# Attention value products in pairs, a channel norm in the merge, and other reorderings in a four-mixer decoder kernel

## The edit

- Attention: the value products of two steps are issued one after the other, behind every second step, and ScalarE copies their two results one after the other.
- Half 0: the channel norm of block 1 moves from the query stretch to the merge; its squares are made behind the queries; GpSimd does its centring in place of VectorE; the first four merge units go (0, 0), (1, 0), (0, 1), (1, 1) as (j, b).
- Half 0: the first short convolution of tile 1 is issued between convolution taps; its copies stand ahead of the convolution's; the convolution's taps are cut into other pieces (the first sixteen taps of block 0 into fours with two norm parts behind each, where they were twos with one).
- Half 3: the roots of half 2's final norm move behind the first two queries, their banks are held until the fourth, and the final multiplies stand later among the queries and gates.
- The order in which weights and inputs are requested at the start is the same in both files.

```diff
--- before.py
+++ after.py
@@ -470,6 +470,11 @@
 
+    def units(H):
+
+        order = [(j, b) for j in range(8) for b in range(2)]
+        return [(0, 0), (1, 0), (0, 1), (1, 1)] + order[4:] if H == 0 else order
+
     FIN = ((6, 7), (4, 5), (0, 1), (2, 3))
@@ -669,7 +674,8 @@
         def attend(H, s):
-            if 0 <= s - 2 < 16:
+            if s % 2 and s > 1:
+                weighted(H, s - 3)
                 weighted(H, s - 2)
@@ -766,7 +772,7 @@
         def norm_out(H, i, n):
-            p = bank(take(("ny", H, i), ("ny_ln", H, i)), (n,))
+            p = bank(take(("ny", H, i), ("ny_ln", H, i), H == 2), (n,))
             pe.wait_ge(*ev("yp_a" if H == 2 else "ny_a", H, i))
@@ -788,9 +794,10 @@
             glu(0, 3, 0)
-            for k in range(8):
-                conv(0, 2 * k, 2)
+            for k in range(0, 8, 2):
+                conv(0, 2 * k, 4)
                 norm1_part(1, k)
+                norm1_part(1, k + 1)
             conv(0, 16, 4)
@@ -800,18 +807,19 @@
             glu(0, 3, 1)
-            short(0, 0, 1, ((1, 0, 5), (1, 5, 5)))
-            conv(1, 10, 5)
+            short(0, 0, 1, ((1, 0, 4), (1, 4, 4)))
+            conv(1, 8, 4)
             keys(0, 0)
-            conv(1, 15, 4)
+            conv(1, 12, 4)
             values(0, 0)
-            conv(1, 19, 4)
             keys(0, 1)
+            conv(1, 16, 4)
             keys_turn(0, 0)
-            conv(1, 23, 4)
             values(0, 1)
-            conv(1, 27, 4)
             keys_turn(0, 1)
+            table1(0)
+            short(0, 1, 0, ((1, 20, 4), (1, 24, 4)))
+            conv(1, 28, 3)
 
@@ -827,22 +835,18 @@
                 keys_turn(H, 1)
-            else:
-                table1(0)
-                short(0, 1, 0)
             for i in range(12):
                 if 0 <= i + AHEAD[H] < 8:
                     gate_u(H, i + AHEAD[H])
                 if i < 8:
                     query(H, i)
-                if H == 0 and i == 1:
-                    channel_norm_mean(0, 1)
                 if 0 < i < 8:
                     query_turn(H, i - 1)
-                if H == 0 and i == 2:
-                    channel_norm_square(0, 1)
                 if H == 0 and i == 3:
                     short(0, 1, 1)
+                if H == 3 and i == 3:
+                    banks.release(("ny", 2, 0))
+                    banks.release(("ny", 2, 1))
                 if H and i in (3, 6):
@@ -862,11 +866,12 @@
             short(H, 3, 1)
-            for j in range(8):
-                for b in range(2):
-                    for ni in range(3):
-                        merge(H, j, b, ni)
-                    attend(H, 2 * j + b + 1)
+            if H == 0:
+                channel_norm(0, 1)
+            for u, (j, b) in enumerate(units(H)):
+                for ni in range(3):
+                    merge(H, j, b, ni)
+                attend(H, u + 1)
 
@@ -1086,7 +1091,7 @@
         def channel_mean(H, b):
             ac.wait_ge(*ev("cl_1", H, b))
-            m = fresh(("cl", H, b), ("cl_c", H, b, 3))
+            m = fresh(("cl", H, b), ("cl_pc" if H == 0 and b else "cl_c", H, b, 3))
             ac.activation(out=m, in_=bank(banks.at(("cl_1", H, b))), func=AF.Identity, scale=1.0 / 512).then_inc(*done("cl_mean", H, b))
@@ -1202,12 +1207,10 @@
             values(0, 1)
+            short_copy(0, 1, 0)
+            short_tap(0, 1, 0)
             for c in range(4):
                 conv_out(c, 1)
-            short_copy(0, 1, 0)
-            for c in range(4):
-                channel_square(0, 1, c)
-            short_tap(0, 1, 0)
 
@@ -1216,28 +1219,20 @@
                 key(H, 0)
-                if H == 3:
-                    ny_root(2, 0)
                 values(H, 0)
                 key(H, 1)
-                if H == 3:
-                    ny_root(2, 1)
                 values(H, 1)
             for i in range(12):
-                if H == 0 and i == 4:
-                    query(0, 4)
-                    channel_out(0, 1)
-                    query(0, 5)
                 if 0 <= i + AHEAD[H] < 8:
                     gate_u(H, i + AHEAD[H])
-                if i < 8 and (H or i not in (4, 5)):
+                if i < 8:
                     query(H, i)
-                if H == 0 and i == 1:
-                    channel_mean(0, 1)
+                if H == 0 and i > 7:
+                    channel_square(0, 1, i - 8)
+                if H == 3 and i < 2:
+                    ny_root(2, i)
                 if H == 0 and i == 3:
-                    short_copy(0, 1, 1)
-                    channel_root(0, 1)
-                    short_tap(0, 1, 1)
+                    short(0, 1, 1)
                 if H and i in (3, 6):
@@ -1252,23 +1247,30 @@
             short(H, 3, 1)
-            for u in range(16):
-                j, b = divmod(u, 2)
+            if H == 0:
+                channel_mean(0, 1)
+            for u, (j, b) in enumerate(units(H)):
                 if u:
                     soft(H, u, 0)
                 merge(H, j, b, 0)
+                if H == 0 and u == 0:
+                    channel_root(0, 1)
                 if u:
                     soft(H, u, 1)
                 merge(H, j, b, 1)
                 merge(H, j, b, 2)
-                if u:
+                if u % 2 == 0 and u:
+                    attended(H, u - 2)
                     attended(H, u - 1)
                 turned(H, u)
+                if H == 0 and u == 1:
+                    channel_out(0, 1)
 
         def tail(H):
             more = H + 1 < NP
             merge_last(H, 0, 0)
             merge_last(H, 0, 1)
+            attended(H, 14)
             attended(H, 15)
@@ -1720,10 +1722,8 @@
                 ct = centred[c]
-                if b:
-                    ve.wait_ge(*ev("cl_y", 0, 0, c))
                 if c == 3:
-                    ve.wait_ge(*ev("cl_var", 0, b))
+                    ve.wait_ge(*ev("cl_var", 0, 0))
             tt(ct, yC[:, c, cols(b)], FA[fa.at(("cl", H, b))], ALU.subtract).then_inc(*done("cl_c", H, b, c))
@@ -1736,16 +1736,17 @@
             tt(sq, mean, mean, ALU.mult).then_inc(*done("cl_m", H, b))
-            for c in range(3):
+            for c in range(3 if H or b == 0 else 0):
                 channel_sub(H, b, c)
             ve.wait_ge(*ev("cl_2", H, b))
             ve.wait_ge(*ev("cl_m", H, b))
             stt(rs[b], bank(banks.at(("cl_2", H, b))), 1.0 / 512, sq, ALU.mult, ALU.subtract).then_inc(*done("cl_var", H, b))
-            channel_sub(H, b, 3)
+            if H or b == 0:
+                channel_sub(H, b, 3)
 
         def channel_scale(H, b):
             ve.wait_ge(*ev("cl_rs", H, b))
-            ve.wait_ge(*ev("cl_c", H, b, 3))
+            ve.wait_ge(*ev("cl_pc" if H == 0 and b else "cl_c", H, b, 3))
             for c in range(4):
@@ -1821,18 +1822,14 @@
                 key_c(0, 1)
+                offsets(0)
+            key_put(H, 0)
+            if H:
+                key_c(H, 1)
+            if H == 0:
+                short(0, 1, 0)
                 for r in range(2):
                     fill_queries(0, r)
-                offsets(0)
-            key_put(H, 0)
-            if H == 3:
-                final_pair(0, FIN[0])
-            if H:
-                key_c(H, 1)
-            if H == 3:
-                final_pair(1, FIN[0])
-            if H == 0:
-                short(0, 1, 0)
             query_a(H, 0)
@@ -1840,17 +1837,12 @@
                 query_c(H, i - 1)
-                if H == 0 and i == 1:
-                    channel_mean(0, 1)
                 if H == 0 and i == 3:
-                    short_edge(0, 1, 1)
-                    short_mul(0, 1, 1)
-                    short_keep(0, 1, 1)
-                    channel_scale(0, 1)
-                    short_taps(0, 1, 1)
-                    short_out(0, 1, 1)
-                if H == 3 and i in (2, 3, 6, 7):
-                    final_pair(i % 2, FIN[1 + i // 6])
+                    short(0, 1, 1)
+                if H == 3 and i in (1, 2):
+                    final_pair(i - 1, FIN[0])
+                if H == 3 and i in (4, 5):
+                    final_pair(i - 4, FIN[1])
                 if H and i in (3, 6):
@@ -1860,6 +1852,8 @@
                 gate_stats(H, ti)
+                if H == 3 and ti in (3, 5):
+                    final_pair(ti // 4, FIN[2])
             mix(H, 0, 0)
@@ -1872,12 +1866,15 @@
             short(H, 3, 1)
-            for u in range(16):
-                j, b = divmod(u, 2)
+            if H == 0:
+                channel_mean(0, 1)
+            for u, (j, b) in enumerate(units(H)):
                 if u:
                     soft_max(H, u)
                 merge(H, j, b, 0)
                 soft_scale(H, u)
+                if H == 0 and u == 1:
+                    channel_scale(0, 1)
                 if H == 3 and 0 < u < 3:
@@ -2175,6 +2172,14 @@
 
+        def channel_sub(c):
+            if c == 0:
+                po.wait_ge(*ev("cl_mean", 0, 1))
```

(31 more changed lines are left out.)

## The program it belongs to

```python
def conformer_conv(z, w_dw, b_dw, ln_g, ln_b):
    a, gate = jnp.split(z, 2, axis=-1)
    y = a * jax.nn.sigmoid(gate)
    y = causal_depthwise_conv(y, w_dw) + b_dw          # 31 taps
    y = layernorm(y, ln_g, ln_b)                       # the channel norm
    return jax.nn.silu(y)
...
    # sliding_window_attention: 128 queries against 256 keys, per head
    scores = jnp.einsum('bnqhgd,bnkhd->bnhgqk', qb, kb).astype(jnp.float32) * (HEAD_DIM ** -0.5)
    scores = jnp.where(valid[None, :, None, None], scores, -jnp.inf)
    m = jnp.maximum(jnp.max(scores, axis=-1, keepdims=True), sink)
    p = jnp.exp(scores - m)
    probs = (p / (jnp.sum(p, axis=-1, keepdims=True) + jnp.exp(sink - m))).astype(v.dtype)
    out = jnp.einsum('bnhgqk,bnkhd->bnqhgd', probs, vb)
...
    for l in range(DEPTH):
        xn = rmsnorm(x, norm_mix[l])
        z_a, z_b, q, k, v, z_d, z_g = jnp.split(xn @ w_in[l], PROJ_SPLITS, axis=-1)
        y_a = spatial_gating(jax.nn.gelu(z_a, approximate=False), sg_ln_g[l], sg_ln_b[l], sg_w[l], sg_b[l])
        y_b = conformer_conv(z_b, cv_w[l], cv_b[l], cv_ln_g[l], cv_ln_b[l])
        y_c = sliding_window_attention(rotary(q), rotary(k), v, attn_sinks[l])
        y_d = short_gated_conv(z_d, sc_w[l])
        branch = jnp.einsum('nbsc,ncd->nbsd', jnp.stack([y_a, y_b, y_c, y_d]), w_branch[l])
        gates = jax.nn.sigmoid(z_g.reshape(b, s, N_BRANCH, D_MODEL))
        x = x + jnp.einsum('bsnd,nbsd->bsd', gates, branch) @ w_out[l]
        hn = rmsnorm(x, norm_ffn[l])
        gate, up = jnp.split(hn @ w_gate_up[l], 2, axis=-1)
        x = x + (jax.nn.silu(gate) * up) @ w_down[l]
    return rmsnorm(x, norm_final)
```

## Baseline

| | before |
|---|---|
| time, median of 3 runs | 2343.14 us (2342.93 to 2343.9) |
| profiled execution | 2341.67 us, span 2340.4 us |
| spans of the 8 cores | 2337.5 to 2340.4 us |
| TensorE matmul busy | 2299.5 us (98%) |
| TensorE weight load busy | 1082.9 us (46%) |
| VectorE / ScalarE / GpSimd busy | 1526.8 / 857.7 / 512.2 us |
| chain that ended last | PE 95%, DVE 2%, issue 1%, DMA 1%, ACT 1% |

### One profiled run, no edit

One profiled execution on the slowest core, in us unless ns is written; L12 is line 12 of the kernel. 1 busy time (PEld: TensorE's weight loads), 2 busy tenths in 40 slices (PEclk: granted clock), 3 DMA queues, 4 the chain that ended last, 5 costly groups with the idle time before them and its releaser, 6 DMA issues.

```text
span 2340.4 us, 38920 instructions; the slowest of 8 cores (2337.5 to 2340.4 us)
## 1 busy us (share of the span) xinstructions
PE 2299.5 (98%) x12698; PEld 1082.9 (46%) x12698; DVE 1526.8 (65%) x2541; ACT 857.7 (37%) x1785; POOL 512.2 (22%) x558
## 2 busy tenths in 40 slices
PE   6999999999999999999999999999999999999998
PEld 3444444444444444444444444444444444444445
DVE  3676547999557555999945654699975775453224
ACT  3454545222144554411133555431115445432112
POOL 1143332000124334100102433400013333320000
PEclk9999999999999999999999999999999999999999
DMA  7333377343554347543354435843335543564333
GB/s 166 63 60 69 57 173 146 72 79 61 126 104 82 55 84 194 113 84 69 80 127 81 76 68 120 179 90 72 67 69 99 110 84 66 104 136 81 67 63 97
DMA packets 54963, 221.99 MB, mean 95 GB/s; under 512 B 5360, under 2 KB 12144, under 8 KB 44272
## 3 DMA queue, kind: packets, MB, share of 16 engines
q0 software_dynamic: 27072, 163.85, 39.4%
q1 hardware_dynamic: 27408, 55.48, 7.5%
q10 hardware_dynamic: 288, 0.17, 0.0%
HBM read 366.55 MB, written 16.78 MB: 164 GB/s over the span
## 4 chain that ended last, share of the span: by engine, by line
PE 95%; DVE 2%; issue 1%; DMA 1%; ACT 1%; POOL 0%; DVEq 0%; ACTq 0%; SPq 0%; POOLq 0%
PE psum L487 71%; PE psum L735 13%; PE psum L619 2%; PE psum L529 2%; PE psum L651 1%; PE psum L668 1%; DVE arena L1397 1%; PE psum L642 1%; DMA arena<-win 1%; PE psum L549 1%; PE psum L518 1%; PE psum L593 0%; DVE arena L1400 0%; PE psum L611 0%; DMA arena<-x 0%
## 5 line engine op out<-in xcount | busy, mean ns | idle before, releaser
L487 PE MATMUL psum<-arena 128*128 128x512 bf16 (+1 forms) x8104 | 1791.2, 377 | 4.0 <-DVE arena L1400 2.4
L487 PEld LDWEIGHTS psum<-arena 128*128 128x128 bf16 x8104 | 790.6, 98 | 926.5 <-issue 14.4
L1397 DVE SCALAR_TENSOR_TENSOR arena<-arena 128x1024 f32<-128x1024 bf16 (+5 forms) x672 | 639.6, 982 | 73.0 <-ACT arena L977 32.4
L2125 POOL TENSOR_TENSOR arena<-arena 128x512 f32<-128x512 f32 (+3 forms) x324 | 393.9, 1220 | 711.6 <-DVE arena L1397 497.9
L1397 DVE SCALAR_TENSOR_TENSOR arena<-arena,psum 128x512 f32<-128x512 f32 (+1 forms) x288 | 196.8, 685 | 322.4 <-PE psum L487 219.9
L735 PE MATMUL psum<-arena 128*128 128x512 bf16 x1408 | 332.6, 379 | 0.0
L1400 DVE TENSOR_TENSOR arena<-psum,arena 128x512 bf16<-128x512 f32 (+1 forms) x288 | 197.8, 691 | 171.2 <-PE psum L487 117.1
L1149 ACT ACTIVATE arena<-psum 128x512 f32<-128x512 f32 x176 | 104.9, 597 | 460.5 <-PE psum L735 446.2
L735 PEld LDWEIGHTS psum<-arena 128*128 128x128 bf16 x1408 | 137.7, 98 | 166.2
L1400 DVE TENSOR_TENSOR arena<-arena 128x4 f32<-128x4 f32 (+8 forms) x311 | 156.1, 517 | 57.3 <-ACT arena L977 14.1
L1137 ACT ACTIVATE arena<-psum 128x512 f32<-128x512 f32 x192 | 114.5, 596 | 182.4 <-PE psum L487 180.3
(11 more groups left out here) (110 smaller groups left out, 1079.0 us busy)
## 6 DMA issues: line engine op xcount, KB each, us to landing
arena<-wgu POOLq DMA_DIRECT2D x44, 1024.0 KB, 8.7
arena<-win POOLq DMA_DIRECT2D x48, 768.0 KB, 8.8
arena<-win POOLq DMA_DIRECT2D x26, 1024.0 KB, 11.4
arena<-wdn POOLq DMA_DIRECT2D x32, 704.0 KB, 6.1
arena<-wbr POOLq DMA_DIRECT2D x16, 768.0 KB, 8.3
arena<-wout POOLq DMA_DIRECT2D x8, 1024.0 KB, 14.3
xmid<-arena SPq DMA_DIRECT2D x16, 512.0 KB, 7.9
arena<-x SPq DMA_DIRECT2D x24, 256.0 KB, 6.3
```

What stands on the lines that cost most here:

```text
L487: ins = pe.matmul(out, lhsT=w[:, k * width + lo:k * width + lo + 128], rhs=rhs(k), start=k == 0, stop=k == nk - 1)
L1397: return ve.scalar_tensor_tensor(out=out, in0=in0, scalar=scalar, in1=in1, op0=op0, op1=op1)
L2125: return po.tensor_tensor(out=out, in0=in0, in1=in1, op=op)
```

## A guess before measuring

TensorE, busy 98% of the span, was taken to bound the kernel, so only its work or idle gaps could give time back. Terms 6.4 + 1.5 + 0.8 + 0.5 = 9.2 us gave 2334 us, between 2329 and 2340.

## On the chip

The edit saved 0.61% of the run time.

| | before | after |
|---|---|---|
| time, median | 2343.52 us (4 runs) | 2328.95 us (lowest 2328.51) |
| ratio | | 0.9939, 95% interval 0.9924 to 0.9953 |
| profiled execution, its span | 2341.67, 2340.4 us | 2328.51, 2327.5 us |
| spans of the 8 cores | 2337.5 to 2340.4 us | 2319.0 to 2327.5 us |

The kernel became 14.3 us faster (2343.5 x 0.0061), between 11 and 18 us by the interval. In some executions of any of these kernels the cores of a die run some per cent slower at a lower clock, as in one of the four of the changed kernel; ratios and comparisons leave such executions out.

What follows compares the result with a forecast made beforehand.

Steps and rivals of the forecast that it cites:

- Value products: Attention in four halves: pairing drops 8 of 16 changes between 64-column and 128-column work in each, 0.2 us apiece, 6.4 us.
- First stretch of half 0: First half-block of half 0: four fewer changes between convolution tiles and full tiles, 0.8 us.
- feared delay of the first query copies: Half 0: ScalarE evicts the convolution behind a short tap, delaying these copies; included in the 1.5 us net.
- Channel norm in the merge: Half 0: VectorE's multiplies and centring leave the query stretch for the merge, where VectorE has slack; 1.5 us net.
- Half 3: Key rotation's 2.71 us wait behind the roots goes, but TensorE waits longer for the query weights' transfer; 0.5 us.
- The other side: Half 0: third gate's transfer and delayed convolution eviction each stall TensorE several microseconds, clocks fall after: 2349 us; slower 0.05.

## Review

### Why the prediction was right in direction and low in size

The kernel was forecast to gain 9.2 us, to 2334 us, with a range of 2329 to 2340 us; it gained 14.3 us and took 2328.95 us, just at the fast end. The direction was right. The main cause of the outcome is two things of similar weight: the value products in pairs, 7.7 us when they alone were changed, and the new order of half 0's first stretch, 5.4 us when it alone was changed. They make 13.1 of the 14.3 us. One step of the forecast, the channel norm in the merge, missed. That the time still came out near the forecast is in part luck, as errors of both signs met: 6.4, 0.8, 1.5 and 0.5 us were counted for the pairs, the first stretch, the norm and half 3, and the runs and traces gave 7.7, 5.4, about 0 and 0.8 us.

**Value products.** The forecast said that each product pays a fixed cost for passing from 128-column to 64-column work and back, and counted 32 of 64 such passages, at 0.2 us each. The mechanism held. With each product cut in two around the transposes, so with 60 passages more, the kernel took 13.6 us more, 0.23 us each. The size was a little low: 0.2 came from taking eight weight loads (0.25 us) as the product's own time, while two attention steps with their products in a pair take 0.24 us less than two with a product each, 7.7 us for 32.

**First stretch of half 0.** This is the term that was mis-sized most: 0.8 us were counted for four fewer changes between convolution tiles and full tiles in block 0 (block 1 has one more), and the part brought 5.4 us. What the changes alone bring, no run shows. Missed was a stop of TensorE that no engine releases and that ends 2.2 to 2.5 us after a packet of instructions started, 2.1 us long in the median of the cores before and 1.0 us after, and the fall of the clock behind it: 3.4 us at the lower level on seven of eight cores before, on none after. Missed too was that the keys of both blocks come earlier, so that VectorE's chain, which the queries wait for, starts earlier: from the first query rotation to the first mix the kernel with the new first stretch alone took 1.6 us less. The feared delay of the first query copies behind the convolution's eviction did not cost what the better start brought: with this part alone the first query rotation came 3.2 us earlier after the channel norm of block 0, not later.

**Channel norm in the merge.** The forecast said that VectorE has slack in the merge, so that the waits of the queries would go at a net gain of 1.5 us. That step failed. The query stretch did shorten by 3.7 us, but the kernel with this part alone took as long as before (ratio 1.0001), and the stages behind the queries, up to the scores of step 4, grew by 4.2 us. The norm's own matmuls moved along, and the transposes of the first attention steps waited 2.0 us for the scaled probabilities. VectorE does have room there; it waited 2.40 us itself, because ScalarE was held for 5.5 us (195.84 to 201.38 us in the changed kernel) by the norm's output and two table loads ahead of the step's exponentials. The slack was looked for on the wrong engine. Without this part the changed kernel took 2329.7 and 2330.1 us, a ratio of 0.9942 to the kernel before against 0.9939 with it: 0.7 us, which is inside the noise.

**Half 3.** The forecast said that the key rotation's wait of 2.7 us would go and be taken up by the wait for the query weights, for a gain of 0.5 us. That held on the slowest core: its wait for the weights grew from 1.23 to 3.92 us, and the stretch became 0.8 us shorter. With this part alone the kernel took 2342.7 us, no gain that can be seen. It didn't hold on four of the eight cores, which waited 1.7 us or less for a transfer; core 1 took 5.4 us less in that stretch. The metric doesn't see them.

**The other side.** The forecast feared that the third gate's weights, requested one step later, would stall TensorE for several microseconds. A stall is there, but a small one: at the first product with these weights TensorE waits 0.74 us on core 3 and 0.57 us on core 7 of the changed kernel, and on no core of the kernel before. Core 3:

```profile
213.65 1.67 PE L492 MATMUL psum<-arena 128*128 128x512 bf16 x7 [0.74 <-DMA arena<-win]
```

The clock did not fall behind it.

### What to carry to other kernels

Where small matmuls use another tile shape than their neighbours, count the passages between shapes in the instruction order, price one from two steps that differ only in it, and group same-shaped work until its results are needed. Moving work away from where the bounding engine waits for it only pays if the place it goes to has slack at that moment, and on every engine that the moved work needs; table loads count as part of it. Before a stage is credited to a change, compare it in kernels that leave it alone: one stage here differs by 1.7 us between two kernels with the same instructions in it. When one core's wait is for a transfer, read all cores before expecting the slowest to follow.

### What the runs showed of the hardware

- One passage from full tiles to 64-column tiles and back costs TensorE 0.22 to 0.24 us. The profile books it as busy time, not as idle: TensorE's busy time was 2299.5 us before, 2291.8 us with 32 passages fewer and 2312.0 us with 60 more, with 12698 matmuls each time.
- TensorE stops at fixed places of its instruction list, with no releaser named (at matmuls 318, 444, 938 or 939, and 1065 or 1066, where they show), for up to 3.2 us in the kernel before. The stop moves with the list, not with the work, and the one at 1065 or 1066 ends 2.2 to 2.5 us after a 16 KB packet of instructions started.
- The granted clock fell to its lower level for 3.4 us behind the stop at matmul 1066 on seven of eight cores of the kernel before. On core 3, where the stop was shortest (1.54 us), it did not; with the norm alone it stayed up on three cores behind stops of 1.8 to 2.6 us.
- The same transfer of query weights in half 3 held four cores for 3.6 to 4.0 us and the other four for 0 to 1.7 us in one execution of the changed kernel, with each of the pairs 0 and 1, 2 and 3, 4 and 5, 6 and 7 holding one of either kind. Whether the two of a pair disturb each other's transfers was not tested.
